# Multiplying a zero tile in the planned gaps of TensorE

## The chip, the cores and the metric

The kernel runs on all 8 cores of one Trainium2 chip, as one program with one launch. Each core takes 2 of the 16 sequences and does the whole block on them; nothing is exchanged between the cores. The metric is the device time of the slowest core, in microseconds. The three timed runs of the kernel before took 1834.46, 1840.61 and 2045.81 us, with a median of 1840.61. A further execution was profiled; all rows below are from its slowest core, core 3.

## The reference, cut to what matters

One layer of a hybrid encoder block on x of 16 x 2048 x 1024 float32, cut here to its steps:

```
h = rms_norm(x, norm1_g)
lru_x, lru_gate, q, k, v = split(h @ w_in)             # 1024 x 2560
lru_x = causal_dwconv(lru_x, width 4)
out_a = gelu(lru_gate) * rg_lru(lru_x)                 # two block-diagonal gates, then a scan
w     = softmax1 - lam * softmax2                      # 4 heads, 2 maps each, chunk-causal mask, T5 bias
out_b = rms_norm(w @ v) * (1 - lambda_init)
x = x + concat(out_a, out_b) @ w_out                   # 1024 x 1024
gate, val = split(rms_norm(x, norm2_g) @ ffn_w_up)     # 1024 x 6144
gate = causal_dwconv(gate, width 3)
x = x + (gelu(gate) * val) @ ffn_w_down                # 3072 x 1024
return rms_norm(x, final_norm_g)
```

## The kernel before, in words

A core's 4096 tokens are cut into 8 groups of 512. For each group there are stages: N (norm and transpose of x), A (q, k and v of the group), L (the recurrent branch), G (its gate), B (attention of the group's queries over all keys so far), C (output projection, residual, second norm), F1 (gate half of the up projection, with convolution), F2 (GeLU, value half, product) and F3 (down projection, residual, final norm). Weights go as bf16 slabs of 512 KB through two rings, ringA and ringF. On first use a slab is loaded as float32, cast (L726, L727) and written back to DRAM; later uses load the bf16 copy.

All matmuls write one of 8 PSUM banks (tile `pb`). Those that the text speaks of: L812 and L830 are the projections (`mm_fm`, `mm_tm`), two nodes of 4 matmuls of 512 columns for each bank; L1004 is q times k, L1037 is probabilities times v, L1026 the exponential between them on ScalarE; L784 and L1079 are transposes; L934 and L936 the two gate products of stage L; L1140 the product with the GeLU (L1132) in F2.

What sets the order is a planner, `Sched`. Stages hand it nodes: an engine, a cost in us, the tiles that are read and written, a priority. `schedule` places one node at a time on its engine at the earliest time t that costs, free buffers and free banks allow, and keeps the list `order` of (node, t). The t are estimates from cost formulas; on the chip they are not used. Then the nodes are recorded in that order, each engine's instructions with semaphore waits that follow from the tiles:

```
            placed += 1
            order.append((n, t))
        self.order = order
        self.est = max(n.fin for n in nodes)
        for n, t in order:
            self._emit_node(n)
```

An engine runs its list strictly in order, so a node that waits holds back all later nodes of that engine. `_emit_node` adds the waits: a node that writes a bank waits for the engines that last read it; TensorE does not wait for itself.

Of the kernel before, what the change touches and what calls it, by code (L numbers as in the profile page):

```python
# [9 lines left out]
F32 = mybir.dt.float32  # L10
BF16 = mybir.dt.bfloat16
# [73 lines left out]
class Sched:  # L85
# [70 lines left out]
    def op(self, eng, cost, fn, reads=(), writes=(), **kw):  # L156
        return self.node({eng: cost}, fn, reads, writes, **kw)


    def schedule(self, policy):  # L160
# [18 lines left out]
        attn = policy["attn"]  # L179
# [7 lines left out]
        def find_slots(v, t, used):  # L187
            p = v.pool
            if v.n == 1:
                order = policy["slots"](v, p)  # L190
                best = None
                for i in order:
                    if p.owner[i] is None and (p, i) not in used and (best is None or p.free_at[i] < p.free_at[best]):
                        best = i
                        if p.free_at[i] <= t:
                            break
                return None if best is None else ([best], p.free_at[best])
            best = None
            for i in policy["slots"](v, p):
                if i + v.n <= p.n and all(p.owner[j] is None for j in range(i, i + v.n)):  # L200
                    at = max(p.free_at[j] for j in range(i, i + v.n))
                    if best is None or at < best[1]:
                        best = (list(range(i, i + v.n)), at)
            return best

        order = []
        while placed < len(nodes):
            best = None
            for e in engs:
# [5 lines left out]
                for n in av:  # L215
                    t = n.ready + slack.get(e, 0.0)
                    if t < fe:
                        t = fe
# [5 lines left out]
                    for v in n.opens:  # L224
                        f = find_slots(v, t, used)
# [5 lines left out]
                        if f[1] > t:  # L231
                            t = f[1]
# [5 lines left out]
                    key = (tt, n.pri, n.i)  # L238
# [11 lines left out]
            _, n, sl, t, e = best  # L250
# [29 lines left out]
            for s in n.succs:  # L280
                m = nodes[s]
# [15 lines left out]
            order.append((n, t))  # L297
        self.order = order
        self.est = max(n.fin for n in nodes)
        for n, t in order:  # L300
            self._emit_node(n)


# [170 lines left out]
def build(nseq, S, pk_off, npar, nsmall, st_off, nst):  # L474
# [18 lines left out]
    with ExitStack() as st:  # L493
        S_ = Sched(nc, st)
        T = lambda name, shape, dt: st.enter_context(nc.sbuf_tensor(name, shape, dt))
# [12 lines left out]
        aT = T("aT", [128, 24, G], BF16)  # L508
        bdw = T("bdw", [128, 2, 4, 128], BF16)
        ident = T("ident", [128, 128], BF16)  # L510
        sm = T("sm", [128, 256], F32)
        xc = T("xc", [128, 2, G], F32)
        xcb = T("xcb", [128, G], BF16)
        thr = T("thr", [128, G], F32)
# [10 lines left out]
        psum = st.enter_context(nc.psum_tensor("pb", [128, 8, 512], F32))  # L525
        block = st.enter_context(nc.Block())

        P_ps = Pool_("ps", 8, psum=True)
# [23 lines left out]
        smn = [0]  # L552
        b_sm = {}

        def smalloc(name, n):
            SM[name] = (smn[0], n)
            smn[0] += n
            assert smn[0] <= 256
            b_sm[name] = Buf(name)

        def smv(name, a=0, b=None):
# [3 lines left out]
        for name, n in [("lam", 1), ("neglam", 1), ("e1", 1), ("e2", 1), ("s1", 1), ("s2", 1), ("cneg", 4), ("nba", 4),  # L565
                        ("nbx", 4), ("c2neg", 4), ("subg2", 1), ("mhalf", 1), ("rs", 8), ("rs2n", 4), ("sso", 4),
                        ("rstdo", 4), ("tmp4", 4), ("lq", 128)]:
            smalloc(name, n)
        for kind in ("n1", "n2", "nf"):
            for par in range(2):  # L570
                for t in range(NT):
                    smalloc("ss%s%d%d" % (kind, par, t), 1)
                    smalloc("rs%s%d%d" % (kind, par, t), 1)
# [24 lines left out]
        op = S_.op  # L598
# [13 lines left out]
        def load_x(src_d, gi, t, tile, pool_, reads=(), **kw):  # L612
# [13 lines left out]
             writes=[b_stg2], dma=(nst - 128) * 512, tag="stg", pri=-4.99)  # L626
# [40 lines left out]

        TRB = 1.5


        chain = {}
        uses, casts = {}, {}
# [530 lines left out]
        for gi in range(ngrp):  # L1203
# [6 lines left out]
            if nxt:  # L1210

                e = 0.1 if gi + 2 == ngrp else 0.0
# [8 lines left out]
        attn = [0, 0, 0]  # L1221

        def slots(v, p):
# [6 lines left out]
            if attn[1] == 0 and attn[2] == 0:  # L1230
                return (5, 6, 7, 4, 3, 2, 1, 0)
            return (5, 6, 7)

        S_.schedule({"attn": attn, "slots": slots,
                     "slack": {"pe": 0.15}})
        S_.wait_all_dma("sp")
        S_.emit(block)
# [8 lines left out]
def _run(inputs, nseq, S, ncores):  # L1246
    pk, stp = pack_params(inputs)
    params = pk.build()
    stage = stp.build()
    key = (nseq, S)  # L1250
    if key not in _CACHE:
        _CACHE[key] = build(nseq, S, pk.off, pk.n, pk.small, stp.off, stp.n)
    nc = _CACHE[key]
    x = np.ascontiguousarray(np.asarray(inputs["x"], np.float32))
    f32c = lambda a: np.ascontiguousarray(np.asarray(a, np.float32))
    w_in = f32c(inputs["w_in"][0])
    w_out = f32c(inputs["w_out"][0])
    w_up = f32c(inputs["ffn_w_up"][0])
    w_dn = f32c(inputs["ffn_w_down"][0])
    in_maps = []  # L1260
    for c in range(ncores):
        xs = x[c * nseq:(c + 1) * nseq].reshape(nseq * S, D)
        in_maps.append({"x": np.ascontiguousarray(xs), "w_in": w_in, "w_out": w_out, "w_up": w_up, "w_down": w_dn,
                        "params": params, "stage": stage})
    res = run_bass_kernel_spmd(nc, in_maps, core_ids=list(range(ncores)))
    outs = [np.asarray(r["out"], np.float32).reshape(nseq, S, D) for r in res.results]
    return np.concatenate(outs, axis=0)
# [7 lines left out]
```

How the kernel before makes its waits and increments, by code:

```python
            def body(e):  # L373
                for fn, waits, sem, inc in self.prog[k]:
                    for s, v in waits:
                        e.wait_ge(self.sems[s], v)
                    if fn is not None:
                        fn(e).then_inc(self.sems[sem], inc)
```

## Time and profile before

| what | value |
|---|---|
| timed runs, median | 1840.61 us |
| lowest and highest timed run | 1834.46 and 2045.81 us |
| profiled execution | 1832.03 us |
| its span on the slowest core, core 3 | 1830.5 us |
| spans of the other cores | 1812.5 to 1827.5 us |
| TensorE (PE) busy | 1699.0 us, 93% |
| VectorE (DVE), ScalarE (ACT), GpSimd (POOL) busy | 65%, 60%, 25% |
| matmuls in the span | 9440 |
| mean granted clock of TensorE, core 3 | 0.974 |

A line of the page gives an engine's busy time, and the chain of waits says, from the last instruction back, which work or wait ended last at each moment. The granted clock is 1.00 or 0.50 of 2.4 GHz at any moment of this profile; a figure between the two is a mean over a stretch.

### The profile page before, as it was taken

Reading aid. Unit: us, or ns where it says so; the run is one execution under the profiler, and the core shown is the slowest. Engines: PE = TensorE matmul, PEld = TensorE weight load, DVE = VectorE, ACT = ScalarE, POOL = GpSimd, SP = SyncE. Lnnn points to the kernel's source line nnn. Section 1 sums busy time; section 2 is a strip of 40 time slices with the busy share of each in tenths; the row PEclk is TensorE's granted clock in tenths of the full one; section 3 lists DMA queues with packets and bytes.
Section 4 is the critical chain, followed back from the end, with each engine's and each line's share of the span. In section 5 each row is a group of like instructions: output and inputs, shape, how many; then the busy total and the mean of one; then the engine's idle time right before and its main releaser. Section 6 shows DMA issues by size and latency. Waiting matters only on the chain.

```text
span 1830.5 us, 32047 instructions; the slowest of 8 cores (1812.5 to 1830.5 us)
## 1 busy us (share of the span) xinstructions
PE 1699.0 (93%) x9440; PEld 796.0 (43%) x9440; DVE 1183.1 (65%) x2036; ACT 1093.0 (60%) x1437; POOL 459.3 (25%) x636
## 2 busy tenths in 40 slices
PE   4878887998989999998999999999999999999997
PEld 1334343444444444453444444444444444453443
DVE  3677977458666384846977296835768276756834
ACT  5666785557863478744674277635876378842811
POOL 2432855116531130201312032301212031201300
PEclk8898999999999999999999999999999999999999
DMA  9894788987786844747468746576438654246544
GB/s 280 255 319 152 213 276 266 298 294 249 252 249 184 240 135 147 195 141 238 164 201 245 218 165 210 168 211 212 158 106 243 192 180 165 82 156 192 202 139 138
DMA packets 177130, 371.99 MB, mean 203 GB/s; under 512 B 74560, under 2 KB 74816, under 8 KB 176832
## 3 DMA queue, kind: packets, MB, share of 16 engines
q1 hardware_dynamic: 176960, 369.95, 64.7%
q8 instruction: 79, 1.29, 0.3%
q14 instruction: 91, 0.75, 0.1%
HBM read 294.40 MB, written 59.77 MB: 193 GB/s over the span
## 4 chain that ended last, share of the span: by engine, by line
PE 72%; issue 7%; ACT 6%; DMA 6%; DVE 5%; POOL 3%; SPq 1%; DVEq 0%; ACTq 0%; POOLq 0%
PE pb L812 37%; PE pb L830 25%; PE pb L1037 6%; PE pb L1004 4%; DMA Va<-w_up 2%; DMA Va<-w_in 2%; ACT PT L1026 1%; POOL ringF L727 1%; DVE aT L906 1%; ACT raw L889 1%; DMA ringA<-wslab 1%; ACT aT L1132 1%; ACT thr L941 1%; DVE facc L906 1%; ACT ringF L726 0%
## 5 line engine op out<-in xcount | busy, mean ns | idle before, releaser
L812 PE MATMUL pb<-hT,ringF 128*128 128x512 bf16 x3072 | 712.3, 384 | 18.5 <-ACT raw L889 5.3
L812 PEld LDWEIGHTS pb<-hT,ringF 128*128 128x128 bf16 x3072 | 289.7, 99 | 380.4 <-issue 68.5
L1026 ACT ACTIVATE PT<-pb,prm 128x1024 bf16<-128x1024 f32 (+1 forms) x288 | 306.2, 1063 | 159.3 <-PE pb L1004 75.7
L830 PE MATMUL pb<-ringF,aT 128*128 128x512 bf16 x1536 | 354.5, 379 | 1.7 <-DVE aT L1140 1.5
L812 PE MATMUL pb<-hT,ringA 128*128 128x512 bf16 x1024 | 256.0, 397 | 17.4 <-ACT ringA L726 7.9
L798 POOL TENSOR_TENSOR sm<-sm 128x1 f32<-128x1 f32 (+1 forms) x128 | 107.7, 844 | 653.2 <-DVE sm L795 648.4
L1155 DVE TENSOR_TENSOR xf<-pb,xf 128x512 f32<-128x512 f32 x192 | 131.7, 688 | 207.5 <-PE pb L830 205.9
L830 PEld LDWEIGHTS pb<-ringF,aT 128*128 128x128 bf16 x1536 | 145.3, 98 | 178.8 <-issue 13.3
L1140 DVE TENSOR_TENSOR aT<-pb,aT 128x512 bf16<-128x512 f32 x192 | 130.9, 685 | 113.7 <-PE pb L812 111.2
L1037 PE MATMUL pb<-Va,PT 128*128 128x129 bf16 x2176 | 173.7, 223 | 9.3 <-ACT PT L1026 8.1
L1037 PEld LDWEIGHTS pb<-Va,PT 128*128 128x128 bf16 x2176 | 143.6, 99 | 80.2 <-issue 32.8
L812 PEld LDWEIGHTS pb<-hT,ringA 128*128 128x128 bf16 x1024 | 99.7, 101 | 148.9 <-issue 50.3
L906 DVE SCALAR_TENSOR_TENSOR facc<-raw,prm,facc 128x512 f32<-128x512 f32 x192 | 144.3, 754 | 27.1 <-ACT facc L900 20.8
L889 ACT ACTIVATE raw<-pb 128x512 f32<-128x512 f32 x185 | 110.1, 596 | 77.2 <-PE pb L812 51.7
L906 DVE SCALAR_TENSOR_TENSOR aT<-raw,prm,facc 128x512 bf16<-128x512 f32 x192 | 148.6, 777 | 5.6 <-DVE facc L906 0.9
L1004 PE MATMUL pb<-qT,KT 64*128 64x512 bf16 (+3 forms) x640 | 110.4, 357 | 35.7 <-ACT PT L1026 35.6
L900 ACT ACTIVATE facc<-raw,prm 128x512 f32<-128x512 f32 x156 | 127.2, 815 | 26.9 <-DVE raw L889 8.0
L1021 DVE TENSOR_TENSOR pb<-pb,prm 128x512 f32<-128x512 f32 (+1 forms) x152 | 90.8, 597 | 27.9 <-PE pb L1004 25.7
L830 PE MATMUL pb<-ringA,mixT 128*128 128x512 bf16 x448 | 102.9, 379 | 0.3 <-DMA mixT<-ob 0.3
L885 POOL COPY raw<-fhalo 128x2 f32<-128x2 f32 x173 | 70.6, 412 | 99.9 <-DVE aT L906 91.7
L1132 ACT ACTIVATE aT<-aT 128x2048 bf16<-128x2048 bf16 x48 | 88.9, 1915 | 0.0
L759 ACT ACTIVATE hb<-xr 128x1024 bf16<-128x1024 f32 x38 | 40.1, 1055 | 70.6 <-DVE xr L1100 54.4
(133 smaller groups left out, 1637.4 us busy)
## 6 DMA issues: line engine op xcount, KB each, us to landing
ringF<-wslab SPq DMA_DIRECT2D x240, 512.0 KB, 4.5
ringA<-wslab SPq DMA_DIRECT2D x98, 512.0 KB, 6.0
xr<-x SPq DMA_DIRECT2D x64, 512.0 KB, 7.5
KT<-w_up SPq DMA_DIRECT2D x36, 512.0 KB, 6.4
Va<-w_up SPq DMA_DIRECT2D x36, 512.0 KB, 6.5
wslab<-ringF SPq DMA_DIRECT2D x36, 512.0 KB, 5.5
x<-xr SPq DMA_DIRECT2D x32, 512.0 KB, 3.8
xf<-x SPq DMA_DIRECT2D x32, 512.0 KB, 7.8
```

The lines of the kernel that those rows point to most:

```text
L798: op("pool", 1.0, lambda e: e.tensor_tensor(out=smv(rsn, 0, n), in0=smv(ssn, 0, n), in1=smv("mhalf").to_broadcast([128, n]), op=ALU.pow), ...
L812: last = e.matmul(bank(p), lhsT=w[:, kk, cc * 128:(cc + 1) * 128], rhs=src[:, hf * 4 + kk, :], start=(hf == 0 and kk == 0), stop=(hf == 1 ...
L830: last = e.matmul(bank(p), lhsT=src[:, k0 + hf * 4 + kk, t * 128:(t + 1) * 128], rhs=w[:, kk, :], start=(hf == 0 and kk == 0), stop=(hf == ...
L889: return e.activation(out=o, in_=bank(p), func=AF.Copy) if e is nc.scalar else e.tensor_copy(out=o, in_=bank(p))
L900: return e.activation(out=o, in_=i, func=AF.Identity, scale=w_ap[:, n:n + 1], bias=b_ap)
L906: nd = op("dve", dve_us(512, ptr=1), lambda e, k=k, last=last: e.scalar_tensor_tensor(out=out if last else tile[:, v.s, :], in0=raw[:, r_. ...
L1004: last = e.matmul(psum[:, s.s + c, n0:n0 + n], lhsT=KT[c * 64:(c + 1) * 64, j // NT, h, (j % NT) * 128:(j % NT + 1) * 128], rhs=qT[c * 64: ...
L1026: op("act", act_us(2 * N, ptr=1), lambda e, s=s, pt=pt, N=N, h=h: e.activation(out=PT[:, pt.s, :, 0:N], in_=psum[:, s.s:s.s + 2, 0:N], fun ...
L1037: last = e.matmul(psum[:, acc[ab].s, off:off + 129], lhsT=PT[:, pt.s, c, q0:q0 + 128], rhs=Va[:, j, h, 0:129], start=(j == 0 and rr % 3 == 0),
L1132: op("act", act_us(2048, "sb"), lambda e, k=k: e.activation(out=aT[:, 4 * k:4 * k + 4, :], in_=aT[:, 4 * k:4 * k + 4, :], func=AF.Gelu_app ...
L1140: op("dve", dve_us(512), lambda e, p=p, fc=fc: e.tensor_tensor(out=aT[:, fc, :], in0=bank(p), in1=aT[:, fc, :], op=ALU.mult), reads=[p], w ...
L1155: return e.tensor_tensor(out=xs, in0=bank(p), in1=xs, op=ALU.add)
```

## The change

After planning, a new method `_warm` walks the planned order once more and records it. In front of a TensorE node whose planned start t lies later than the planned end of the TensorE node before it, it puts `count` matmuls of a zero tile, with count = the planned gap times 0.8, divided by 0.216 us and rounded down. They write a PSUM bank that by the plan nobody holds (`live`) and whose last reader was done at most 0.3 us after the gap began (`at`). The result is never read. Each such group is one node more, with the waits that its bank and the zero tile ask for. The zero tile is one 128 x 128 bf16 tile, cleared once by VectorE as its first instruction; 128 bytes a partition of the tile `sm` are given up. Order and costs of all other nodes are as before.

```diff
-        for n, t in order:
+        self._warm(policy.get("warm"))
+
+    def _warm(self, fill):
+        last = {}
+        for k, (n, t) in enumerate(self.order):
+            for v in n.vts:
+                if v.pool.psum:
+                    last[v] = k
+        live, at = {}, {}
+        end = 0.0
+        for k, (n, t) in enumerate(self.order):
+            if n.eng == "pe" and fill is not None:
+                count = int((t - end) * fill[1] / 0.216)
+                banks = [j for j in range(8) if j not in live and at.get(j, 0.0) <= end + 0.3]
+                if count and banks:
+                    j = max(banks, key=lambda j: (j >= 5, -at.get(j, 0.0)))
+                    self._emit_node(fill[0](j, count))
+                end = t + n.alts["pe"]
...
             self._emit_node(n)
...
+        zero = T("zero", [128, 128], BF16)
-        sm = T("sm", [128, 256], F32)
+        sm = T("sm", [128, 224], F32)
...
+        op("dve", 0.1, lambda e: e.memset(zero[:], 0.0), writes=[b_zero], pri=-20)
+        def idle(j, count):
+            n = Node()
+            n.eng, n.dma, n.reads, n.writes = "pe", 0, [b_zero], [bank_bufs[j]]
+            def f(e):
+                for _ in range(count):
+                    last = e.matmul(psum[:, j, :], lhsT=zero[:], rhs=zero[:].unsqueeze(1).to_broadcast([128, 4, 128]),
+                                    start=True, stop=True)
+                return last
...
-        S_.schedule({"attn": attn, "slots": slots,
+        S_.schedule({"attn": attn, "slots": slots, "warm": (idle, 0.8),
```

In the built program this makes 43 groups with 340 matmuls of 128x512 on TensorE. Of the 340, 126 stand in the first eight groups, in stages N, G and L of the first 512 tokens; 37 in the last two; the other 33 groups have 1 to 21. Nothing else moves on any engine. In the lists below a name `pb<-zero` is a group that was added; line numbers of the changed file are 26 to 45 higher.

TensorE's start. Of before, `hb` and `ident` are the transposes of x, `hT,ringA` the first projections:

```order
L784 MATMUL pb<-ident,hb 128x128 x32
L812 MATMUL pb<-hT,ringA 128x512 x64
L934 MATMUL pb<-xcb,bdw 128x512
L936 MATMUL pb<-xcb,bdw 128x512
L812 MATMUL pb<-hT,ringA 128x512 x32
```

and of the change:

```order
L707 MATMUL pb<-zero 128x512 x31
L829 MATMUL pb<-ident,hb 128x128 x8
L707 MATMUL pb<-zero 128x512 x7
L829 MATMUL pb<-ident,hb 128x128 x8
L707 MATMUL pb<-zero 128x512 x8
L829 MATMUL pb<-ident,hb 128x128 x8
L707 MATMUL pb<-zero 128x512 x9
L829 MATMUL pb<-ident,hb 128x128 x8
L707 MATMUL pb<-zero 128x512 x6
L857 MATMUL pb<-hT,ringA 128x512 x32
L707 MATMUL pb<-zero 128x512 x42
L857 MATMUL pb<-hT,ringA 128x512 x12
```

Eight groups break up what were two unbroken runs; behind the last row shown come groups of 10 and 13.

TensorE about 300 us into the span, at the end of the second group's attention (`ob` is the attention output before its transpose, `mixT` the input of the output projection). Of before:

```order
L812 MATMUL pb<-hT,ringF 128x512 x32
L934 MATMUL pb<-xcb,bdw 128x512
L936 MATMUL pb<-xcb,bdw 128x512
L1079 MATMUL pb<-ident,ob 128x128 x4
L812 MATMUL pb<-hT,ringF 128x512 x32
L830 MATMUL pb<-ringA,mixT 128x512 x48
```

and of the change:

```order
L857 MATMUL pb<-hT,ringF 128x512 x32
L979 MATMUL pb<-xcb,bdw 128x512
L981 MATMUL pb<-xcb,bdw 128x512
L707 MATMUL pb<-zero 128x512 x21
L1124 MATMUL pb<-ident,ob 128x128 x4
L857 MATMUL pb<-hT,ringF 128x512 x16
L707 MATMUL pb<-zero 128x512 x7
L857 MATMUL pb<-hT,ringF 128x512 x16
L875 MATMUL pb<-ringA,mixT 128x512 x48
```

A group of 21 stands ahead of the transposes, and one of 7 in the middle of the 32 projections behind them.

TensorE's end, the last group's F1, F2 and F3 (`hT,ringF` are the up projection's halves, 192 matmuls each, `ringF,aT` the down projection). Of before:

```order
L1037 MATMUL pb<-Va,PT 128x129 x4
L830 MATMUL pb<-ringF,aT 128x512 x64
L830 MATMUL pb<-ringA,mixT 128x512 x64
L830 MATMUL pb<-ringF,aT 128x512 x28
L812 MATMUL pb<-hT,ringF 128x512 x384
L830 MATMUL pb<-ringF,aT 128x512 x192
```

and of the change:

```order
L1082 MATMUL pb<-Va,PT 128x129 x4
L875 MATMUL pb<-ringF,aT 128x512 x64
L875 MATMUL pb<-ringA,mixT 128x512 x64
L875 MATMUL pb<-ringF,aT 128x512 x28
L707 MATMUL pb<-zero 128x512 x18
L857 MATMUL pb<-hT,ringF 128x512 x192
L707 MATMUL pb<-zero 128x512 x19
L857 MATMUL pb<-hT,ringF 128x512 x192
L875 MATMUL pb<-ringF,aT 128x512 x192
```

A group of 18 stands ahead of the gate half, and one of 19 ahead of the value half.

## Rows read from the trace of the kernel before

**Rows 1.** The page: TensorE's busy line, and its granted clock in 40 slices.

```profile
PE 1699.0 (93%) x9440; PEld 796.0 (43%) x9440; DVE 1183.1 (65%) x2036; ACT 1093.0 (60%) x1437; POOL 459.3 (25%) x636
...
PEclk8898999999999999999999999999999999999999
```

**Rows 2.** Cores: span, and mean granted clock of TensorE.

```profile
core 3: 1830.5 us, clock 0.974
...
core 5: 1827.5 us, clock 0.980
```

**Rows 3.** Stretches: start:end, length, PE busy (matmuls), PEclk, DMA share, GB/s.

```profile
875.13:1687.50 812.37, 795.97 (x4493) 1.00 0.58 180
```

**Rows 4.** Six stretches at half clock before 180 us: one, and their sum.

```profile
79.83:83.24 3.41, 3.41 (x9) 0.50 0.78 210
...
sum 40.96, PE 33.21; mean PE 5.54
```

**Rows 5.** Six stretches at half clock from 305 us on: two, and their sum.

```profile
305.11:311.93 6.82, 4.69 (x15) 0.50 0.80 98
...
506.49:509.90 3.41, 3.41 (x12) 0.50 0.39 150
...
sum 30.72, PE 24.97; mean PE 4.16
```

**Rows 6.** Sum of the stretches 247.08:250.49 and 482.60:486.01, both at half clock.

```profile
sum 6.82, PE 6.31; mean PE 3.15
```

**Rows 7.** Chain of waits, 0 to 50 us: start, us, what ended last.

```profile
7.31 12.91 DMA Va<-w_in
...
26.16 17.86 DMA Va<-w_in
```

**Rows 8.** Timeline of PE, 476 to 510 us: start, us, work, count, [idle before].

```profile
488.38 12.25 PE L812 MATMUL pb<-hT,ringF 128*128 128x512 bf16 x56
```

**Rows 9.** Timeline of PE, 0 to 50 us.

```profile
11.65 1.01 PE L784 MATMUL pb<-ident,hb 128*128 128x128 bf16 x8 [11.65 <-DVE sm L795]
...
40.21 5.28 PE L812 MATMUL pb<-hT,ringA 128*128 128x512 bf16 x12 [7.54 <-ACT ringA L726]
45.84 4.48 PE L812 MATMUL pb<-hT,ringA 128*128 128x512 bf16 x20 [0.35 <-ACT ringA L726]
```

**Rows 10.** Timeline of DVE, 0 to 12 us.

```profile
3.15 0.24 DVE L658 TENSOR_SCALAR sm<-prm 128x4 f32<-128x4 f32 x2 [3.15 <-DMA prm<-params]
5.20 0.23 DVE L632 CAST ident<-xf 128x128 bf16<-128x128 f32 x1 [1.81 <-DMA xf<-stage]
```

**Rows 11.** Chain of waits in 506.49:509.90, share of its length by line.

```profile
by line: DMA Va<-w_up 191.4%; DVE ringF L727 40.7%; SPq L742 9.9%; issue 5.5%; SPq L376 2.0%
```

**Rows 12.** Timeline of PE, 286 to 318 us.

```profile
307.24 0.58 PE L1079 MATMUL pb<-ident,ob 128*128 128x128 bf16 x4 [7.24 <-DVE sm L795]
307.62 9.21 PE L812 MATMUL pb<-hT,ringF 128*128 128x512 bf16 x32
```

**Rows 13.** Chain of waits, 60 to 85 us.

```profile
78.40 2.40 POOL ringA L727
```

**Rows 14.** Timeline of PE, 1675 to 1750 us.

```profile
1678.25 6.21 PE L830 MATMUL pb<-ringF,aT 128*128 128x512 bf16 x28
1688.63 47.85 PE L812 MATMUL pb<-hT,ringF 128*128 128x512 bf16 x208 [4.18 <-DMA hT<-hb]
1738.91 11.44 PE L812 MATMUL pb<-hT,ringF 128*128 128x512 bf16 x45 [2.43 <-DVE aT L1140]
```

**Rows 15.** Chain of waits, 1675 to 1745 us.

```profile
1736.06 1.92 ACT aT L1132
...
1738.07 0.70 DVE aT L1140
```

**Rows 16.** Timeline of PE, 50 to 100 us.

```profile
53.35 0.59 PE L934 MATMUL pb<-xcb,bdw 128*128 128x512 bf16 x1 [3.04 <-POOL xcb L931]
...
84.87 4.48 PE L830 MATMUL pb<-ringA,hT 128*128 128x512 bf16 x20 [0.22 <-DVE ringA L727]
```

More of the change, by code:

```diff
@@ L299, in schedule @@
         self.est = max(n.fin for n in nodes)
-        for n, t in order:
+        self._warm(policy.get("warm"))
[15 more added lines that the diff above has]
+                end = t + n.alts["pe"]
+            for v in n.vts:
+                if v.pool.psum:
+                    for j in v.slots:
+                        live[j] = v
+                    if last[v] == k:
+                        for j in v.slots:
+                            del live[j]
+                            at[j] = max(m.fin for m in (self.nodes[u] for u in v.users))
             self._emit_node(n)
@@ L557, in smalloc @@
             smn[0] += n
-            assert smn[0] <= 256
+            assert smn[0] <= 224
             b_sm[name] = Buf(name)
@@ L668, in build @@
         TRB = 1.5
+        b_zero = Buf()
+        op("dve", 0.1, lambda e: e.memset(zero[:], 0.0), writes=[b_zero], pri=-20)
[7 more added lines that the diff above has]
+                return last
+            n.fn = f
+            return n
+        bank_bufs = P_ps.bufs
         chain = {}
```

## The prediction

> **What bounds the kernel now.** I read the page first, then the clock of the cores, then a table of stretches, then the chain of waits where the table shows something.
>
> The page has TensorE busy for 93% of the span, and the granted clock at 8 or 9 tenths in the first four slices of 46 us and at 9 in all that follow [rows 1]. VectorE follows with 65%. So TensorE is the bound, and from 875 to 1687 us, which is 44% of the span, it is busy 98% of the time at full clock [rows 3]: nothing is to be had there from a clock that stays up. What the change can give lies in the first 875 us and the last 145.
>
> Over the whole span core 3 has a mean clock of 0.974 [rows 2]. As the clock is either 1.00 or 0.50, it spent 2 x 0.026 x 1830.5 = 95 us at half. Those are 16 short stretches of 3.4 to 10.2 us, nearly all behind a wait of TensorE. One of 10.2 us lies before 46 us, one of 6.5 us at the very end when TensorE has no work left, and the other fourteen are in three sums: 41.0 us in six stretches before 180 us [rows 4], 30.7 us in six from 305 us on [rows 5], 6.8 us in two that no added group stands ahead of [rows 6].
>
> The first 46 us are bound by the load of float32 weights: the chain there consists of DMA pieces of 12.9 and 17.9 us [rows 7].
>
> **Prices.** At full clock 56 matmuls of 128x512 take 12.25 us, 0.22 us each [rows 8]; at half clock 12 take 5.28 us, 0.44 us each [rows 9]. The 340 added ones therefore are 75 us of TensorE at full clock, 150 us at half. Since the change puts them where the plan has gaps, what counts is the idle time that the trace has at the same place.
>
> **The change, part by part.**
>
> Clearing the zero tile is one VectorE instruction. The nearest row of its size is a cast of 128x128 in 0.23 us; VectorE waits 3.15 us for its first data anyway [rows 10], so it costs nothing, and without that cover 0.23 us.
>
> The first eight groups, 126 matmuls, fall into the stage that the weight load bounds. TensorE is idle 11.65 us before its first transpose and 7.54 us before the matmul at 40.21 us [rows 9]. Thirty-one matmuls at half clock are 13.6 us, so the first transposes may come 2 us late; the group of 42 is 9.2 us against 7.5. Both end well inside the 17.9 us DMA piece, so they cost nothing, and the 10.2 us at half clock there give nothing back. The groups of 10 and 13 meet an idle time of 0.35 us at 45.84 us and none in the 20 matmuls from there [rows 9]: 23 x 0.22 - 0.35 = 4.7 us too much. Behind them TensorE waits 3.04 us for a GpSimd copy [rows 16], and the casts of weights come last there. I take 0, and keep 4.7 as the high end.
>
> Late stretches with a group ahead. TensorE worked 24.97 us of their 30.7 [rows 5]. In the one at 506.49 the chain does not touch TensorE: it runs over a weight load and a cast [rows 11], so its 3.41 us count nothing. The other five hold 21.56 us of work; at full clock that is half, 10.8 us less, and since TensorE is nearly never idle afterwards [rows 3] it stays gained. The stretch at 305.11, with 4.69 us of work [rows 5], follows an idle time of 7.24 us [rows 12] that gets 21 matmuls, 4.6 us. That leaves 2.6 us open, and I count only half of its 2.3 us. Term: **-9.6 us** (0 to -10.8).
>
> Early stretches with a group ahead. TensorE worked 33.21 us in them [rows 4]. The 3.41 us at 79.83 count nothing: the chain stands on GpSimd, which casts a weight slab from 78.40 to 80.80 us [rows 13]. Half of the remaining 29.8 us is 14.9. But here the chain changes hands between DMA, ScalarE, GpSimd and TensorE every few microseconds; a matmul that ends sooner often meets a cast that is not done, as at 78.40. Ends are 0 and -14.9, no row is nearer to the one than to the other, and I take the middle. Term: **-7.5 us**.
>
> The two stretches without a group keep their half clock [rows 6]: 0.
>
> Groups that meet no gap. The 7 matmuls that split the 32 projections at 307.62 stand where the trace shows no idle time [rows 12]: **+1.5 us**, at full price, since TensorE ends the chain there. The 19 ahead of the last value half fall behind the 192nd of 208 matmuls that run without a break [rows 14]: 4.2 us. They are on no chain at first, because ScalarE's GeLU and the product behind it end last, at 1737.98 and 1738.77 us [rows 15]; TensorE then waits 2.43 us for a bank [rows 14], and that wait swallows as much. 4.2 - 2.43 = **+1.8 us** (0 to 4.2). Eight more groups of 1 to 8 matmuls are longer than the idle time that they meet; the one at 84.87, 4 matmuls against 0.22 us [rows 16], is the worst with 0.5 us after what the pipeline hides; together I estimate **+1.9 us**. The other groups fit their gaps at full clock. What is queued behind a group is all later work of TensorE; a group waits for its bank's last reader, which the plan has done by then, and I price that at 0, with the whole of the misfit above as its bound.
>
> Sum for core 3: -9.6 - 7.5 + 1.5 + 1.8 + 1.9 = **-11.9 us**, a span of 1818.6. Core 5 comes next with 1827.5 us and a clock of 0.980, 73 us at half; 73/95 of the gain is 9.1, which gives 1818.4. So the slowest core ends near 1818.6, and with the 1.5 us that the profiled execution has outside its span the sum is 1820 us against its 1832.0. The other runs shown stand above the profiled one, the lowest by 2.4 us and the median by 8.6. I add 4, half of the median's distance: **1824 us**.
>
> A rule to weigh against this. The rows give a price for lost clock only where TensorE has work and ends the chain: 12 us out of 95. The Trainium skill, in TensorE: Matmul & The Clock Gate, section Terms, estimates the penalty as the throttled time times one minus the granted share. By that rule the estimate would be 95 x 0.5 = 48 us. The trace does not bear it out as a price of the end, for the reasons in the rows on the first 46 us and at 79.83 and 506.49; it is the second rival.
>
> **Rivals.**
>
> 1. Nothing comes back. The early stages are held by weights and casts, and what a faster matmul saves is waited for on ScalarE's exponential a little later. For it: the chains at 0 to 46, 78.40 and 506.49 [rows 7, 11, 13]. Against it: the long unbroken work behind 305, 868 and 1687 us. The gain is 0 and the misfits cost up to 1.5 + 4.2 + 1.9 + 4.7 = 12.3 us: 1832 to 1844 us. Chance 0.20.
>
> 2. All half-rate time counts. If in every stretch TensorE's work were the last to be waited for and the lost half came back whole, 95 x 0.5 = 48 us would go: 1784 us, faster by 2.6%. Against it: 17 us of the 95 lie in the load-bound start and in the idle end, and TensorE worked only 33.21 + 24.97 + 6.31 = 64.5 us in the rest [rows 4 to 6], so even with all of it on the chain the most is 32 us. Chance 0.04.
>
> 3. The change does not do what it says, and is slower for it. A zero tile may not count as activity; then the clock falls as before, the groups run at 0.44 us, and they are twice as long as planned. Ahead of the first 48 us stand 126 of them beside the weight load; the other 214 take 214 x 0.22 = 47 us more than planned. The fifth of each gap that the plan leaves open takes up a quarter of 47, 12 us. With the misfits of 5 us and no gain that is +40 us: 1872 us, slower by 2.2%. It decides once some 37 us of added work are not hidden. For it: no row shows a matmul on zeros. Against it: each gap begins at the clock that the work before it had, so a part of each group runs at 0.22 us. Chance 0.06, half of it over 2%.
>
> The forecast, a small gain of some 4 to 20 us, has 0.70.
>
> **Numbers.** The measurement tells a change from none at about 2%, here 37 us. Forecast, rival 1 and half of rival 3 lie within: 0.93. Faster is rival 2, 0.04; slower the other half of rival 3, 0.03. The range takes the ends of the unknown terms from the profiled execution: all of the early and late terms and no misfit is -25.7, 1806 us; no gain and all misfits is +12.3, 1844 us. The lower end would need every bound at once, so I set **1808 to 1844 us**.
>
> **What would show it right or wrong.** In the profile after: 9780 matmuls; a mean clock of 0.99 or more on core 3 with the remaining half-rate time near 247 and 480 us; TensorE's first work well before 11.65 us; the transposes at 307 us come earlier by some 5 to 9 us, while the work up to 46 us does not; a wait of under 1 us in place of the 2.43 us at 1738.91; a stretch from 875 to 1687 us of the same length. The prediction is wrong if the clock stays at 0.974, if groups run at 0.44 us behind the first 50 us, or if the shift at 307 us is zero.

## The result, and the profile after

The four timed runs of the changed kernel took 1821.93 to 1822.71 us, median 1822.53; the prediction was 1824, range 1808 to 1844. The ratio to the kernel before is 0.9918, 95% interval 0.9889 to 0.9946: about 15 us faster (10 to 20), under the 2% bound, and the interval does not reach 1. (Runs in which one die ran slower, at a mean clock down to 0.81, are left out of every ratio here.) The prediction's sum, 1820 against 1832, is a ratio of 0.993, inside that interval; the forecast of 1824, against the same 1832, is 0.996, just outside it.

The page of the changed kernel, as [rows 1], and the row of the added matmuls (busy us, mean ns of one, idle us before):

```profile
PE 1754.0 (96%) x9780; PEld 820.7 (45%) x9780; DVE 1182.6 (65%) x2037; ACT 1092.6 (60%) x1437; POOL 461.4 (25%) x636
...
PEclk9999999999999999999999999999999999999999
...
L707 PE MATMUL pb<-zero 128*128 128x512 bf16 x340 | 83.5, 390 | 2.8 <-DVE zero L698 1.5
```

All 340 are there, the first four slices are now at 9 tenths too, and the groups waited only 2.8 us in all for a bank or for their tile.

Its cores, as [rows 2]:

```profile
core 2: 1821.1 us, clock 0.988
core 3: 1814.6 us, clock 0.988
...
core 5: 1808.8 us, clock 0.997
...
die 0 (median of its cores): 1816.4 us, clock 0.988
die 1 (median of its cores): 1805.9 us, clock 0.996
```

Core 5 went from 1827.5 to 1808.8 us [rows 2] and from 73 us of half-rate time to 11 (2 x 0.003 x 1808.8). Die 0 shows something that the trace of before does not have anywhere, a third level of the clock. Core 2, three neighbouring stretches (start:end, length, PE busy, PEclk, DMA share, GB/s):

```profile
1160.20:1172.27 12.07, 12.07 (x58) 1.00 0.90 268
1172.27:1180.30 8.03, 8.03 (x33) 0.81 0.97 299
1180.30:1190.00 9.70, 9.70 (x47) 1.00 0.53 140
```

TensorE is busy throughout, and the clock falls to 0.81 for 8 us in the middle of its work. Such stretches add up to 87 us on core 2; where they come from is the first experiment.

The places of the prediction. Core 3's start, timeline of PE, against [rows 9]:

```profile
1.48 9.38 PE L707 MATMUL pb<-zero 128*128 128x512 bf16 x31 [1.48 <-DVE zero L698]
10.79 0.61 PE L829 MATMUL pb<-ident,hb 128*128 128x128 bf16 x8
...
27.63 9.88 PE L707 MATMUL pb<-zero 128*128 128x512 bf16 x42
37.87 2.75 PE L857 MATMUL pb<-hT,ringA 128*128 128x512 bf16 x12 [0.36 <-ACT ringA L771]
...
45.20 2.97 PE L707 MATMUL pb<-zero 128*128 128x512 bf16 x13
48.01 1.89 PE L857 MATMUL pb<-hT,ringA 128*128 128x512 bf16 x8
```

The 12 projections that took 5.28 us at half clock take 2.75, and they start 2.3 us earlier; the last 8 before the recurrent branch start at about 48 us in both. The first 31 zero matmuls took 9.38 us, not the 13.6 us of half clock, so the first transposes come 0.9 us earlier and not 2 us late.

The same core some 300 us in, against [rows 12]:

```profile
286.36 4.69 PE L707 MATMUL pb<-zero 128*128 128x512 bf16 x21
293.76 0.58 PE L1124 MATMUL pb<-ident,ob 128*128 128x128 bf16 x4 [2.71 <-DVE sm L840]
294.14 4.92 PE L857 MATMUL pb<-hT,ringF 128*128 128x512 bf16 x16
298.90 1.67 PE L707 MATMUL pb<-zero 128*128 128x512 bf16 x7
300.41 3.62 PE L857 MATMUL pb<-hT,ringF 128*128 128x512 bf16 x16
```

The group of 21 leaves 2.71 us of the wait open, and the 16 matmuls behind it still take 4.92 us, more than the 3.62 of the next 16: part of them is at half clock. All this comes 13 us earlier than before on this core, where 5 to 9 were predicted; on the mean of the cores that are compared below it is 6.2 us (4.5 to 9.4).

The same core at the end, against [rows 14]:

```profile
1716.29 4.95 PE L707 MATMUL pb<-zero 128*128 128x512 bf16 x19
1721.07 39.23 PE L857 MATMUL pb<-hT,ringF 128*128 128x512 bf16 x181
```

The 19 stand in full ahead of the value half, and the 181 matmuls behind them run without a break: the wait of 2.43 us for a bank is gone, as predicted.

### The profile page after: what moved, and what is told of

It reads as the page before. It is cut to its first block, busy times and chain, and to the rows that moved or that the text cites. A ratio compares the mean times of both kernels' runs of the same rounds, so it can differ in the third digit from the quotient of the medians.

```text
span 1821.1 us, 32740 instructions; the slowest of 8 cores (1802.5 to 1821.1 us)
## 1 busy us (share of the span) xinstructions
PE 1754.0 (96%) x9780; PEld 820.7 (45%) x9780; DVE 1182.6 (65%) x2037; ACT 1092.6 (60%) x1437; POOL 461.4 (25%) x636
## 3 DMA queue, kind: packets, MB, share of 16 engines
q8 instruction: 82, 1.34, 0.3%
## 4 chain that ended last, share of the span: by engine, by line
PE 74%; issue 6%; DMA 6%; ACT 5%; DVE 5%; POOL 3%; SPq 1%; DVEq 0%; ACTq 0%; POOLq 0%
PE pb L857 36%; PE pb L875 26%; PE pb L1082 6%; PE pb L1049 4%; DMA Va<-w_up 3%; POOL ringF L772 2%; ACT PT L1071 1%; DMA Va<-w_in 1%; PE pb L707 1%; DMA xr<-x 1%; ACT ringF L771 1%; DMA KT<-w_in 1%; ACT aT L1177 1%; DVE aT L951 1%; ACT raw L934 1%
## 5 line engine op out<-in xcount | busy, mean ns | idle before, releaser
L857 PE MATMUL pb<-hT,ringA 128*128 128x512 bf16 x1024 | 245.5, 384 | 5.6 <-ACT raw L934 1.1
L707 PE MATMUL pb<-zero 128*128 128x512 bf16 x340 | 83.5, 390 | 2.8 <-DVE zero L698 1.5
```

Of the source, the lines that this page charges most:

```text
L857: last = e.matmul(bank(p), lhsT=w[:, kk, cc * 128:(cc + 1) * 128], rhs=src[:, hf * 4 + kk, :], start=(hf == 0 and kk == 0), stop=(hf == 1 ...
```

## The experiments

The theories. **The clock:** time comes from work that no longer runs at half clock behind a wait, where TensorE ends the chain. **Being at work:** it comes from TensorE's activity itself. **Luck of one order:** it is a shift of phases between the engines. And for the level of 0.81: it comes with the chip (A), or with the added work (B).

A number below on a stretch is the time between the starts of two of the kernel's own matmuls, in the profile of the run, as a difference to the kernel before (11 cores of its two profiles). Cores with a level of 0.81, or with records missing, are left out. "Span" is the mean over the cores without that level; the kernel before has 1819.3 us in its first profile. "Clock" is the mean over the same cores, 0.979 before.

One profile is one execution. Every timed run lists span and clock of each core as well, so a third figure is given: "over the runs" is the mean span over all timed runs of a kernel, taken from the dies on which no core's mean clock lies more than 0.006 under the kernel's usual one. The kernel before has 1816.1, 1816.4 and 1816.5 us there in its three sets of runs (25, 36 and 39 dies), so the sets can be compared; a kernel's dies scatter by 1.0 to 1.8 us. Its first profile, 1819.3, was thus some 3 us longer than its mean.

**The kernel before, once more** (no edit).

> The kernel before, once more with a profile, for its granted clock alone. Theory A (the level of 0.81 that the changed kernel's die 0 shows comes with this chip or die): it shows stretches at 0.81 here too, 30 us or more on die 0. Theory B (the added matmuls and the denser work call it up): all its stretches below 1.00 are at 0.50, some 70 to 95 us on each core, and none at 0.81. Span 1830 to 1842 us in either.

Measured: two cores of die 0 show the level of 0.81, so theory A holds: the added work is not needed for it. Core 2 of this run of the kernel before:

```profile
160.00:177.97 17.97, 14.45 (x93) 0.91 0.16 62
177.97:308.80 130.83, 119.34 (x575) 0.81 0.79 242
```

Here one stretch lasts 131 us. The six other cores have no such stretch.

**The changed kernel, once more** (no edit).

> The changed kernel once more. The clock theory: ratio 0.988 to 0.995 to the kernel before, half-rate time 10 to 25 us a core where it was 70 to 95. Theory A and theory B both let die 0 show 10 to 17 stretches at 0.81; if they are gone the time is 1808 to 1815 us.

Measured: ratio 0.9903 (0.9867 to 0.9939). No core shows 0.81. Span 1806.7 us, 12.6 less than in the first profile of before; clock 0.995, half-rate time 18 us a core where it was 76. Over the runs it has 1805.8 us (9 dies), 10.3 less than before, and that is the better figure for the gain of a core. Core 2, which paid for its 0.81 in the first profile, is at 1800.0 us. This is the cleanest look at the change, and its profiled execution took 1816.06 us, below the range's middle: the nearness of 1822.5 to the predicted 1824 is partly the 0.81 on die 0, and so partly luck.

**Only the first eight groups.**

```diff
-                if count and banks:
+                if count and banks and t < 50.0:
```

> Only the first eight groups, 126 matmuls; the other 35 groups are left out. Theory of the prediction (the start is bound by the load of weights, clock there is worth nothing): work at 48 us within 1 us of before, ratio 0.998 to 1.002. Rival (the start's work is on the path): the first attention work comes 2 to 4 us earlier and stays so, ratio 0.997 or less.

Measured: ratio 0.9986 (0.9960 to 1.0011); over the runs 1815.6 us, 0.5 less than before. The work at 52 us starts 0.5 us earlier, which is the scatter; the load of weights holds the start, as predicted. But the 12 us behind it are 1.35 us shorter on every core (scatter 0.24), and that is lost when the first eight groups are left out (next run, +0.26).

**Only the groups behind them.**

```diff
-                if count and banks:
+                if count and banks and t >= 50.0:
```

> Only the 35 groups behind the first eight; the first 126 matmuls are left out. Theory of the prediction: the whole gain is here, the same ratio as with all groups, within 0.002. Rival (the start counts): 2 to 4 us slower than with all groups.

Measured: ratio 0.9908 (0.9858 to 0.9957), span 1804.8, clock 0.992; over the runs 1805.6 us (7 dies), 10.5 less. The whole gain is here. The first 126 matmuls hold the clock up for nothing except those 1.35 us, and the rival's 2 to 4 us did not show.

**Without the groups that meet no gap.**

```diff
+                misfit = any(abs(t - x) < 0.03 for x in (283.41, 1690.42, 225.47, 326.98, 511.13))
-                if count and banks:
+                if count and banks and not misfit:
```

> Five groups left out that meet no idle time in the trace of before: 7 matmuls inside the projections at 307.6 us, 19 ahead of the last value half, and three of 1 or 2; 31 of 340 matmuls. Theory (a group without a gap costs its length, less what the next wait swallows): 1.5 us + 1.2 us + 1 us less than the changed kernel, ratio 0.986 to 0.991 to before; in the trace the work at the last value half starts 4 us earlier, of which 1 to 1.5 us are left behind the wait for the bank. Rival (they keep the clock up behind them and pay for themselves): no difference, and half-rate time behind 1735 us grows on most cores.

Measured: ratio 0.9919 (0.9890 to 0.9949), above the range that the theory gave, and no difference to the change that the ratios can tell. Over the runs it is 1803.4 us (19 dies), 13.0 less than before, where the change, in another set of runs, has 10.3: leaving the five groups out brings 2.7 of the expected 3.7 us. The traces (span 1804.1 against 1806.7) say where.

The 19: from 1689 to 1731 us the change is 1.23 us longer than before on every core. This kernel is 0.29 shorter on two of the five cores counted, and 1.27 to 1.40 longer on the other three. Those three have 3.4 us at half clock behind the wait for the bank, as do five of its eight cores and none in the two profiles of the change. Cores 0 and 5 of this kernel, the 45 matmuls behind the wait:

```profile
1714.92 11.56 PE L858 MATMUL pb<-hT,ringF 128*128 128x512 bf16 x45 [2.42 <-DVE aT L1186]
1717.07 9.87 PE L858 MATMUL pb<-hT,ringF 128*128 128x512 bf16 x45 [2.42 <-DVE aT L1186]
```

The granted clock over them (stretches of core 0, then core 5):

```profile
1714.92:1726.20 11.28, 11.28 (x45) 0.85 0.28 100
```

```profile
1717.07:1726.80 9.73, 9.73 (x46) 1.00 0.31 111
```

So the 19 cost 1.5 us where the clock stays up without them, as the theory says, and pay for themselves where it does not, as the rival says.

The 7: from the transposes to the end of the 32 projections, cores at full clock take 9.17 us with them and without. Two of the change's six cores are still at half clock there, and take 10.32 with the 7; without them two such cores take 9.17 and 9.37. Core 5 without them:

```profile
298.24 5.30 PE L858 MATMUL pb<-hT,ringF 128*128 128x512 bf16 x16
303.74 3.61 PE L858 MATMUL pb<-hT,ringF 128*128 128x512 bf16 x16 [0.20 <-ACT ringF L772]
```

The second 16 wait for a cast, at half clock too. So the 7 cost nothing at full clock and some 1.1 us at half clock, 0.3 us on the mean of these cores, which drowns in the scatter from 247 to 311 us (-0.64 us with them, -0.51 without). Between 311 and 369 us this kernel saves 0.43 us on each core, where 2 matmuls stood.

**Half the fill.**

```diff
-        S_.schedule({"attn": attn, "slots": slots, "warm": (idle, 0.8),
+        S_.schedule({"attn": attn, "slots": slots, "warm": (idle, 0.4),
```

> The same gaps filled by 0.4 of their planned length instead of 0.8, 158 matmuls. Theory (what the groups bring is the clock alone, and comes as far as they keep it up): half-rate time between that of before (60 to 95 us a core) and of the change (10 to 28 us), 30 to 55 us; the time between, ratio 0.993 to 0.997. Rival (half the fill is enough): half-rate time as low as with 0.8 behind the first 50 us, and ratio 0.988 or less, since the overruns are smaller.

Measured: clock 0.988, half-rate time 43 us: between the two, as the theory of the clock has it. Ratio 0.9970 (0.9951 to 0.9989), in the expected range. The stretch at 1680 us gives 0.83 of 1.92 us and the one at 123 us 1.26 of 2.45. The span, 1808.2, is nearer to the change than the ratio says; over the runs it is 1809.1 us (19 dies), 7.2 less than before, where the change has 10.3. Fewer matmuls stand where no gap is, and in one place that helps: 9 in place of the 19 leave the stretch from 1689 to 1731 us 0.29 shorter than before on every core counted, with no half clock behind the wait.

**Double the fill.**

```diff
-        S_.schedule({"attn": attn, "slots": slots, "warm": (idle, 0.8),
+        S_.schedule({"attn": attn, "slots": slots, "warm": (idle, 1.6),
```

> The same gaps filled to 1.6 of their planned length, 707 matmuls: the suspected cost doubled. Theory (added work beyond the idle time is paid at 0.22 us a matmul): behind 50 us some 445 matmuls, 96 us, meet about 53 us of idle time, so 43 us too much, less 15 us from the clock, and a start that is 5 to 15 us late: ratio 1.010 to 1.025. Rival (work that waits for other engines absorbs the groups, since the next engine was late anyway): ratio under 1.003.

Measured: ratio 1.0244 (1.0211 to 1.0277), at the upper end of what was expected; clock 0.996; over the runs 1860.0 us, 43.6 more than before. Core 5, timeline of PE:

```profile
1.48 16.14 PE L707 MATMUL pb<-zero 128*128 128x512 bf16 x62 [1.48 <-DVE zero L698]
...
39.53 18.51 PE L707 MATMUL pb<-zero 128*128 128x512 bf16 x85
57.88 2.75 PE L857 MATMUL pb<-hT,ringA 128*128 128x512 bf16 x12
```

The start now bounds: the 12 projections that began at 40.21 us begin at 57.88, and the work at 52 us is 16 us late. The span is 54 us above that of the change for 367 matmuls more, 0.15 us for each: two thirds of their 0.22 us land on the end.

**Groups by the trace instead of the plan.** A table gives the count by TensorE node (46 waits with a median of at least 1 us over the cores). The bank is the free one that was released first by the plan; that its last reader must be done when the gap begins is no longer asked:

```diff
+FILL = {0: 27, 1: 7, 2: 7, 3: 9, 4: 4, 12: 29, 20: 11, 30: 12, 41: 7, 44: 3, 80: 8, 99: 12, 101: 13, 112: 5,
...
-                count = int((t - end) * fill[1] / 0.216)
-                banks = [j for j in range(8) if j not in live and at.get(j, 0.0) <= end + 0.3]
+                npe += 1
+                count = FILL.get(npe, 0)
+                banks = [j for j in range(8) if j not in live]
...
-                    j = max(banks, key=lambda j: (j >= 5, -at.get(j, 0.0)))
+                    j = max(banks, key=lambda j: -at.get(j, 0.0))
```

> The groups are placed by the trace of before instead of the plan: in front of the 46 waits of TensorE that have a median of at least 1 us over the cores, 0.8 of that median, 360 matmuls; none where the trace has no wait. Theory (what the plan's groups lose is misfit, and the uncovered half-rate stretches near 230 to 247 and 480 us): half-rate time under 12 us a core without the end, 2 to 6 us less than the changed kernel, ratio 0.984 to 0.990. Rival (the rest is held by other engines, and more groups meet waits that vary from core to core): the same as the change within 0.002.

Measured: ratio 0.9954 (0.9919 to 0.9989), span 1807.4, clock 0.9955. Over the runs it is 1808.1 us (15 dies), 8.3 less than before, 2 us behind the change. The half-rate time, 15.3 us a core, is the lowest but one of the kernels in this order, and the kernel is not faster than the change: the theory is out, and the time is somewhat worse than the rival's. One reason is the dropped condition on the bank. The page's row of its groups, and core 3:

```profile
L711 PE MATMUL pb<-zero 128*128 128x512 bf16 x360 | 88.7, 391 | 11.2 <-ACT PT L1075 5.3
1529.36 1.02 PE L711 MATMUL pb<-zero 128*128 128x512 bf16 x4 [0.94 <-DVE aT L1189]
```

The groups wait 11.2 us themselves, where those of the change wait 2.8. The group at 1529 us waits 0.94 us, as the kernel's own work did there before, and then comes on top. From 1177 to 1680 us this kernel is 1.1 us longer than before and the change 2.0 shorter. Between 64 and 123 us it is 1.6 longer; that this is because the waits there differ from core to core, as the rival has it, is not shown, since the bank was changed with the places.

Full clock alone does not help either. The stretch at 307 us shows why, core 5, timeline of PE:

```profile
295.09 5.99 PE L711 MATMUL pb<-zero 128*128 128x512 bf16 x27
302.50 0.38 PE L1128 MATMUL pb<-ident,ob 128*128 128x128 bf16 x4 [1.41 <-DVE sm L844]
302.71 3.62 PE L861 MATMUL pb<-hT,ringF 128*128 128x512 bf16 x16
308.21 3.61 PE L861 MATMUL pb<-hT,ringF 128*128 128x512 bf16 x16 [1.88 <-ACT ringF L775]
```

The first 16 projections run at full clock, and then TensorE waits 1.88 us for a weight slab that ScalarE casts. At half clock that wait is 0.20 us (core 5 without the 7, above); the cast ends when it ends.

**A second base, with another order.** The 72 transposes that DMA does from the third group on are done by TensorE through a bank (the path that the first two groups take), and no groups are added:

```diff
-                norm_tile("n2", xi, t, v, hT2, b_hT2, gi > 1)
+                norm_tile("n2", xi, t, v, hT2, b_hT2, False)
...
-        S_.schedule({"attn": attn, "slots": slots, "warm": (idle, 0.8),
+        S_.schedule({"attn": attn, "slots": slots, "warm": None,
```

> A second base, without added groups: the 72 transposes that DMA did from the third group on are done by TensorE through a bank, so the planner makes another order from there on. It takes 29 us more of TensorE and some 50 us of VectorE and ScalarE, which lie beside it for the most part: ratio 1.01 to 1.03 to the kernel before; half-rate time 50 to 95 us a core as there. It stands for the kernel before in the three that follow.

Measured: ratio 1.0073 (1.0033 to 1.0113) to the kernel before, somewhat less than expected; span 1837.9, clock 0.980, half-rate time 72 us; over the runs 1836.4 us (16 dies).

**The second base, filled** (`"warm": (idle, 0.8)`).

> The second base with the planned gaps filled by 0.8, as the change does it: 281 matmuls of zeros. Theory (the gain is that of the clock behind a few waits, whatever the order is): half-rate time 10 to 30 us a core, and 8 to 18 us less than the second base on the mean of the cores, its ratio 0.004 to 0.010 lower. Rival (the gain of the change was a piece of luck of one order): within 3 us of the second base.

Measured: ratio 1.0056 (1.0013 to 1.0099). In its profile all of die 0 is at 0.979 with much 0.81; the four cores of die 1 have a span of 1829.3, 8.6 less than the base, clock 0.997. Over the runs it is 1830.2 us (16 dies), 6.2 less than the base, under the 8 to 18 that the theory gave. The rival asked for less than 3 us and is out by the spans; the two ratios cannot be told apart.

**Transposes as fill.**

```diff
-                    last = e.matmul(psum[:, j, :], lhsT=zero[:], rhs=zero[:].unsqueeze(1).to_broadcast([128, 4, 128]),
-                                    start=True, stop=True)
+                    for q in range(4):
+                        last = e.transpose(psum[:, j, :].bitcast(BF16)[:, q * 128:(q + 1) * 128], zero[:], ident[:])
```

> The filled second base with four transposes of 128x128 of the zero tile in place of each matmul of 128x512: TensorE is at work as long, with another kind of work. If transposes hold the clock up too: time and clock as with matmuls, within 4 us. If they do not, by the theory of the clock: half-rate time of 50 us a core or more, and the time of the second base or up to 10 us above, with TensorE as busy as with matmuls. Rival (being at work brings the gain, whatever the clock): the gain of the matmuls with the clock of the second base.

Measured: ratio 1.0057 (1.0016 to 1.0097), span 1833.3, 4.0 us above that of the zeros as matmuls and 4.6 below the base; clock 0.996. Over the runs it is 1832.0 us (18 dies), 4.4 below the base. So transposes hold the clock up. Core 5, a group at the start, and the stretch that holds it:

```profile
29.86 9.54 PE L708 MATMUL pb<-ident,zero 128*128 128x128 bf16 x168
```

```profile
30.00:45.00 15.00, 15.00 (x226) 1.00 1.00 328
```

168 transposes run at 57 ns each and the clock stays at 1.00 in the 9.54 us that hold almost nothing else. Because both fills raise the clock, this run does not part the clock from being at work.

**Keys as fill.**

```diff
-            n.eng, n.dma, n.reads, n.writes = "pe", 0, [b_zero], [bank_bufs[j]]
+            n.eng, n.dma, n.reads, n.writes = "pe", 0, [b_KT[0][0] if data else b_zero], [bank_bufs[j]]
...
+                    w, m = (KT[:, 0, 0, 0:128], KT[:, 0, 0, :]) if data else (
+                        zero[:], zero[:].unsqueeze(1).to_broadcast([128, 4, 128]))
```

> The filled second base; the groups behind about 130 us multiply 128 by 512 of the first group's keys instead of zeros. Theory (the content is without effect, it is the activity): clock and time as with zeros, within 3 us on the mean of the cores. Rival (zeros count for less, or data cost more clock): half-rate time lower by 10 us or more with the keys, or stretches at 0.81 on all cores in the profile.

Measured: ratio 1.0014 (0.9985 to 1.0043), span 1830.0 against 1829.3 with zeros, clock 0.995 against 0.997, no 0.81 on any core of its profile; over the runs 1830.1 us (19 dies) against 1830.2. The keys stand in 117 of the 281 matmuls; the 164 of the early groups are zeros still. So far, what is multiplied makes no difference that these runs can tell.

## Why the prediction was right or wrong

Terms against the same stretches in the second profile of the change (all cores without 0.81; scatter over the cores in brackets):

| term | predicted, us | measured, us | with only the later groups |
|---|---|---|---|
| first 52 us | 0 | -0.2 (1.0) | -0.7 |
| early stretches, 52 to 205 us | -7.5 | -6.5: 52 to 64 -1.34, 64 to 123 +0.67, 123 to 143 -2.45, 143 to 205 -3.33 | -5.9 |
| 247 to 311 us, with the group of 7 | -1.2 + 1.5 | -0.64 (0.6) | -0.62 |
| 369 to 428 us | -1.5 | -1.41 (0.0) | -1.41 |
| 862 to 873 us | -2.4 | -2.25 (0.0) | -2.25 |
| 1680 to 1689 us | -2.9 | -1.92 (0.0) | -1.92 |
| 1689 to 1731 us, with the group of 19 | +1.8 - 1.6 | +1.23 (0.0) | +1.23 |
| smaller misfits, anywhere | +1.9 | +0.4 at 347 us on every core; elsewhere within the scatter | |
| 1177 to 1680 us | 0 | -2.0 (0.4) | -1.5 |

**Right:** that the gain is small and under 2%, the start that gives nothing to the end, the early term at half its ceiling, and the 2.43 us of wait that swallow part of the 19. The size of the whole, -11.9 us predicted and -10.3 measured over the runs, is right by luck in part: the late term gave 3.4 us less than its sum, the misfits cost some 3 us less, and 2.0 us came from 1177 to 1680 us, which was priced at 0. The clear instance of the mechanism is the stretch at 870 us. Core 3 before:

```profile
870.26 0.61 PE L1004 MATMUL pb<-qT,KT 64*128 64x384 bf16 x4 [2.33 <-ACT PT L1026]
870.83 14.36 PE L812 MATMUL pb<-hT,ringF 128*128 128x512 bf16 x56
```

and after:

```profile
848.61 2.10 PE L707 MATMUL pb<-zero 128*128 128x512 bf16 x9
851.10 0.40 PE L1049 MATMUL pb<-qT,KT 64*128 64x384 bf16 x4 [0.39 <-ACT PT L1071]
851.75 15.70 PE L857 MATMUL pb<-hT,ringF 128*128 128x512 bf16 x72 [0.25 <-issue]
```

Before, 56 projections take 0.256 us each; after, 72 take 0.218. The time until the exponential is there is about as long as it was, 2.10 and 0.39 us against 2.33; the clock behind it differs, at half for 6.83 us (868.30 to 875.13) before and 1.00 throughout after:

```profile
868.30:875.13 6.83, 4.87 (x15) 0.50 0.81 281
```

```profile
851.75:867.28 15.53, 15.53 (x72) 1.00 0.37 117
```

The gain is there in every variant of this order that has this group (-2.17 to -2.54), and -0.42 where it is left out.

**The step that failed** is the term of the late stretches, -9.6 us. It was taken "in full" because the chain named TensorE and TensorE was nearly never idle later. On the mean of the cores it measured -6.2 before the 19 are counted: 1.4 + 2.25 + 1.92 + 0.64. The stretch at 305 us was wrong in kind: its chain names TensorE, but 1.9 us behind it a cast was due, so of the 1.2 us some half came through, and for the same reason the 7 matmuls, priced at 1.5, cost nothing on cores at full clock. The chain of waits shows who was last, not by how much. The stretch at 1687 us was mis-sized because core 3 has 6.8 us of half clock there, where nine of the sixteen cores in the two profiles of before have 3.4. The one at 1738 us was taken from core 3 as well; only one of the other fifteen has it, and it was counted apart from the 19 that remove its wait. On core 3 itself (second profile of the change) the places come near their prices: -1.4, -2.0 and -2.4 us at 424, 868 and 1687 us, and nothing, -0.05, for the 1738 and the 19 together, where +0.2 was predicted. So the step took the half-rate stretches of one core in one execution for those of the kernel.

The other step that failed is the bound of the measurement. The prediction took a change below 2%, 37 us, for one that is not told from none; the interval of the ratio is 0.3% to either side, and around the gain of 15 us it does not reach zero.

**Missed:** what the groups of 10 and 13 do. As overruns they were priced at 0, and they bring the gain of the stretch behind them: the wait of 3.04 us behind them [rows 16] is filled by work pushed into it, the clock stays up, and the next 12 us are 1.3 us shorter. Core 5 in the second profile of the change:

```profile
49.36 1.89 PE L857 MATMUL pb<-hT,ringA 128*128 128x512 bf16 x8
51.48 0.38 PE L979 MATMUL pb<-xcb,bdw 128*128 128x512 bf16 x1 [0.23 <-POOL xcb L976]
```

A group need not stand in the gap to keep the clock over it.

**The added 4 us** were a guess on scatter. In the three later sets of runs the kernel before has medians of 1828.8, 1826.7 and 1834.5 us (those that enter the ratios): the profiled 1832.0 was not low, and nothing was to be added.

**The rivals.** Nothing comes back: out, by the stretches above. All half-rate time counts: out, since half-rate time fell by 58 us a core and the span over the runs by 10.3, under a fifth, not a half. The rule that the prediction cites from the Trainium skill, TensorE: Matmul & The Clock Gate, section Terms, gives 29 us for those 58. Zeros do not count as activity: out, by the clock of 0.995 and by the keys. Of the theories, the luck of one order is out as the whole cause, by the 6.2 us of the second base.

**The clock or being at work.** A fill that keeps TensorE at work without raising its clock was not found. The kernel before parts the two by itself, with no fill at all. Behind its wait at 1738 us, core 3 takes 11.44 us for 45 matmuls [rows 14]; core 1:

```profile
1728.61 9.87 PE L812 MATMUL pb<-hT,ringF 128*128 128x512 bf16 x45 [2.42 <-DVE aT L1140]
```

Core 3 has 3.4 us at half clock in it, core 1 has none (stretches of core 3, then core 1):

```profile
1738.70:1742.12 3.42, 3.21 (x8) 0.50 0.04 12
```

```profile
1728.61:1738.40 9.79, 9.79 (x46) 1.00 0.39 125
```

Wait and work are the same, and 1.57 us are between them. Cores 0 and 5 without the misfits (above) say the same. So half clock behind a wait is a cost of its own; that the rest of the gain is this cost taken away rests on the places where it appears, behind waits, in stretches whose half clock is gone.

What stays open: the 2.0 us between 1177 and 1680 us. Between its groups at 1162 and 1665 us (core 3) the change has none, and the clock is full there on the counted cores of both kernels, so it is not the clock. Half of it is at one place, core 3 before and in the second profile of the change:

```profile
1408.20 0.39 PE L1037 MATMUL pb<-Va,PT 128*128 128x129 bf16 x4 [1.01 <-ACT PT L1026]
1389.34 0.39 PE L1082 MATMUL pb<-Va,PT 128*128 128x129 bf16 x4
```

The wait for the exponential is gone, a shift between the engines; why, no run shows. And no run has one group alone, so what a single group is worth is read from its stretch only.

## What to carry to other kernels

Price half-rate time stretch by stretch: half of TensorE's work in it, where TensorE ends the chain, and only as far as the next engine is late by more than that. Most of it here lay in waits or behind casts, so 58 us less at half clock made 10.3 us. Take the stretches from several cores: one core's are not the kernel's. Fill waits that lie ahead of unbroken work, into a bank that is free when the wait begins. Then leave out the groups that meet no wait in the trace; that was the fastest kernel here over the runs, 13.0 us less than before. Each added matmul with no gap costs up to its 0.22 us, and doubling the fill turned 10.3 us of gain into a loss of 2.4%.

## What the runs showed of the hardware that was not expected

A third granted clock, 0.81, on two or four cores of one die and in some executions: 87 us in pieces of 4 to 8 us on core 2 of the changed kernel, 131 us in one piece on a core of the kernel before, some 160 us on two cores of the kernel without the misfits and on four of the second base filled, and none on any of the eight cores in ten other profiles. The Trainium skill, TensorE: Matmul & The Clock Gate, Part 1, knows it as a peak-current limit of 13/16 that a die takes once three of its cores run dense matmuls, and holds while the load lasts. The level agrees, 0.812. That it holds under load does not: eight cores ran dense matmuls for 1.8 ms without it. Nor does it always take the whole die: in the second profile of the kernel before only cores 2 and 3 have it. In the first profile of the change cores 0 and 1 share all their pieces, and so do cores 2 and 3; counted from each core's own start, ten of the thirteen pieces of the first pair begin within 2 us of one of the second's sixteen.

Transposes on TensorE keep the clock at 1.00 (168 in a row, 57 ns each). The Trainium skill, TensorE: Matmul & The Clock Gate, Part 4, says that the full clock does not engage for transposes; these runs show otherwise.
